# Sparse-attention decoder layer on eight cores: the scaling of the selected-block probabilities moves from VectorE to GpSimd

## The chip, the cores and the metric

The kernel runs on eight cores of one Trainium2 chip. Each core computes 128 of the 1024 token rows, and every core runs the same program on its own inputs; nothing is exchanged between cores. The metric is the device time of the slowest core in microseconds. The engines are called PE (TensorE; PEld is its weight load), DVE (VectorE), ACT (ScalarE), POOL (GpSimd) and SP (SyncE, which issues the DMAs here).

## The reference, cut to what matters

The layer is: norm, one wide input projection, retention, sparse attention, a gated mix of the two, output projection, norm, feed-forward network, norm, an embedding gate. The change touches the sparse attention, whose three branches (compressed, selected, window) are separate softmaxes, each multiplied by its own gate and summed:

```python
p_c = masked_softmax(s_c, valid_c)
o_c = jnp.einsum('bghtn,bgne->bghte', p_c, v_cmp.astype(jnp.float32))
...
p_s = masked_softmax(s_s, valid_sel)
o_s = jnp.einsum('bghtk,bgtke->bghte', p_s, v_g.astype(jnp.float32))
...
return gf[0] * o_c + gf[1] * o_s + gf[2] * o_w
```

There are 16 heads, 16 blocks of 64 keys, and 16 blocks are selected, so the selected branch sees all 1024 keys at or before the row. Everything is float32.

## The kernel before, in words

Five classes run one after the other on every engine: `NormAndKeySums`, `OwnRetention`, `KeysAndValues`, `Attention` and `Tail`. Matrix products of float32 quality are made of three matmuls on high and low parts (`mm3`, L302 to L306). Weights are streamed by SP into a ring of stages; ACT makes the high part of each unit (`split_high`, L285) and DVE the low part (`split_low`, L293), four units ahead of PE.

`Attention` handles the heads in 8 pairs. For each head the probabilities of all three branches lie side by side in one tile `E` (in the profile `probs`): 640 window columns, 128 compressed ones, 1024 selected ones. There are two such tiles, used in turn by the pairs. There are 9 rounds, 0 to 8. Round r makes scores and exponentials of pair r and, beside them, transposes and adds up the values of pair r-1; three units of gate weights are multiplied in each of the rounds 0 to 7. The order of steps on PE, DVE and ACT is written out by hand:

```python
PE_ROUND = "S0 t0 t1 r0 i0 u0 S1 t2 a0 a1 S2 t3 a2 t4 u1 t5 a3 t6 a4 S3 u2 a5 a6".split()
DVE_ROUND = "B0 y0 l0 l1 B1 y1 l2 m0 B2 l3 l4 m1 w0 w1 l5 n0 l6 n1 B3 w2 g0 m2 n2".split()
ACT_ROUND = "h0 h1 w0 X0 h2 e0 X1 h3 h4 o0 w1 w2 h5 e1 h6 o1 X2 Z0 Z1 e2 f0 o2 X3".split()
```

What the letters mean (capitals belong to pair r, small ones to pair r-1 or to the gate weights):

- PE: S0 to S3 are scores (window and compressed keys of the two heads, then selected keys of the two). t0 to t6 transpose the probabilities in seven batches of two blocks (L1317): t0, t1 are window blocks, t2 is a window block and the compressed one, t3 to t6 are the selected blocks. a0 to a6 multiply the transposed batches with the values (L1329, L1330). u0 to u2 are gate projections. i0 and r0 occur in the last round alone and turn the finished gates and the gated retention (L1361).
- DVE: B adds the position bias and takes the minimum (L1241). y is the step that the change touches. l0 to l6 make the low part of a transposed batch (L1254). w makes low parts of weights (L293). g adds up two halves of the output (L1260), m and n belong to the last round (L1269 to L1276).
- ACT: X is the exponential with its sum (L1191), h copies a transposed batch out as its high part (L1203), Z scales the window probabilities by gate over total (L1198), w is the high part of a weight unit (L285), e turns gate columns into tanh values (L1218) and, for the first gate, saves the raw values too (L1216), f copies half of the output.

Who waits for whom: t(i) waits until l(i-2) is done; a(i) waits for l(i); h(i) waits for a(i-2). t2 also waits for the scaled compressed block (`c_cmp`), t3 for both scaled selected rows (`c_sel`, L1311, L1312).

POOL has no written-out order. It runs a loop over the pairs (L1158): first any `sigmoid(n)` that is due (L1150, and for the first two gates products into `gn_row`, L1155), then after the window exponentials the inverse of their sums (L1165), the weights (L1168), and the scaling of the compressed block (L1172). In the iteration of pair 0 it then multiplies `gn_row` with the retention output (L1177) and increments `gained`. The e step of ACT for the first gate waits for that:

```python
if gate == RG:
    act.wait_ge(self.gained, 1)
    nc.scalar.activation(self.raw[:, cols], K.ps[:, self.GATE_BANK, :], ACT.Copy)
```

After the loop POOL runs the last sigmoid, for which i0 on PE waits (`sig_made`, L1346), and two products for the tail (L1539, L1541). The sigmoids stand in the iterations of pairs 2, 3, 4, 6 and 7 and behind the loop; the L1155 products belong to those of pair 3 (two of them) and pair 6 (one).

Of the kernel before, what the change touches and what calls it, by code (L numbers as in the profile page):

```python
# [18 lines left out]
ALU = mybir.AluOpType  # L19
# [4 lines left out]
SEQ, DM = 1024, 1024  # L24
# [284 lines left out]
def units_of(S, name):  # L309

    starts = sorted(S.U.at.values()) + [S.n]
    a = S.U.at[name]
    return a, starts[starts.index(a) + 1]
# [21 lines left out]
def flat(ap):  # L335
    return ap.rearrange("p a n -> p (a n)")
# [5 lines left out]
class NormAndKeySums:  # L342
# [38 lines left out]
    def gpsimd(self, pool):  # L381
        nc, K = self.nc, self.K
        nc.gpsimd.memset(K.power[:, 0:8], -0.5).then_inc(self.one, 1)
        nc.gpsimd.memset(K.power[:, 8:16], -1.0).then_inc(self.one, 1)
        pool.wait_ge(self.one, 2)
        for t in range(NT):
            c = slice(t, t + 1)
            pool.wait_ge(self.squared, t + 1)
            nc.gpsimd.tensor_scalar(self.ss[:, c], self.ss[:, c], 1.0 / DM, EPS, ALU.mult, ALU.add).then_inc(self.mean_made, 1)
            pool.wait_ge(self.mean_made, t + 1)  # L390
            nc.gpsimd.tensor_tensor(self.rstd[:, c], self.ss[:, c], K.power[:, 0:1], ALU.pow).then_inc(self.rstd_made, 1)
# [645 lines left out]
CMP, SEL, WIN = 0, 1, 2  # L1037
E_WIN, E_CMP, E_SEL = 0, WKEYS, WKEYS + P
# [25 lines left out]
class Attention:  # L1064
# [71 lines left out]
    def gpsimd(self, pool):  # L1136
        nc, K = self.nc, self.K
        pool.wait_ge(K.S.used, units_of(K.S, "kw")[1])
        for e in self.E:
            nc.gpsimd.memset(e[:, :, E_CMP + NB:E_SEL], 0.0).then_inc(self.zeroed, 1)  # L1140
        pool.wait_ge(K.kv_masked, 1)
        self.factors = 1
        slots = lambda t, slot: t[:, slot, CMP::2, :]

        def sigmoid(n):

            gate, half = divmod(n, 2)
            sig = self.sig[:, gate, halves[half]]
            pool.wait_ge(K.gate_out, n + 1)
            nc.gpsimd.tensor_scalar(sig, sig, 0.5, 0.5, ALU.mult, ALU.add).then_inc(self.sig_made, 1)  # L1150
            if half and gate in (RG, MA):
                for factor in [self.raw[:], self.sig[:, RG, :]] if gate == RG else [self.sig[:, MA, :]]:
                    pool.wait_ge(self.sig_made, n + 1)
                    pool.wait_ge(self.gained, self.factors)
                    nc.gpsimd.tensor_tensor(K.gn_row[:], K.gn_row[:], factor, ALU.mult).then_inc(self.gained, 1)  # L1155
                    self.factors += 1

        for pair in range(PAIRS):  # L1158
            slot = pair % 2
            for n in range(len(GATES)):  # L1160
                if pair == GATE_ROUND[n] + 1:
                    sigmoid(n)

            pool.wait_ge(self.e_win, 2 * pair + 2)
            nc.gpsimd.tensor_tensor(slots(self.inv, slot), slots(self.total, slot),  # L1165
                                    K.power[:, 8:12].rearrange("p (b h) -> p b h", h=2), ALU.pow).then_inc(self.i_win, 1)
            pool.wait_ge(self.i_win, pair + 1)
            nc.gpsimd.tensor_tensor(slots(self.weight, slot), slots(self.inv, slot),  # L1168
                                    self.gates[:, CMP::2, 2 * pair:2 * pair + 2], ALU.mult).then_inc(self.w_win, 1)
            pool.wait_ge(self.w_win, pair + 1)  # L1170
            e = self.E[slot][:, :, E_CMP:E_CMP + NB]
            nc.gpsimd.tensor_tensor(e, e, self.weight[:, slot, CMP, :].unsqueeze(2).to_broadcast([P, 2, NB]), ALU.mult)\  # L1172
                .then_inc(self.c_cmp, 1)
            if pair == 0:
                pool.wait_ge(self.gn_landed, 16)
                pool.wait_ge(K.o_normed, RH)
                nc.gpsimd.tensor_tensor(K.gn_row[:], K.gn_row[:], flat(K.o[:]), ALU.mult).then_inc(self.gained, 1)  # L1177
        sigmoid(len(GATES) - 1)
        K.tail_products(pool)
# [45 lines left out]
    def vector(self, dve):  # L1225
        nc, K, S = self.nc, self.K, self.K.S

        def take(step, n, pair):
            slot = pair % 2
            e = self.E[slot]  # L1230
            if step == "B":

                hh, br = SCORES[n]
                dve.wait_ge(self.s_win if br == WIN else self.s_sel, 2 * pair + hh + 1)
                if pair == 0:
                    dve.wait_ge(*((self.d_win, 32) if br == WIN else (self.d_sel, 16)))
                nc.vector.nop(nofuse=True)
                parts = (((WIN, E_WIN, WKEYS, self.ps_win[:, 0:WKEYS], self.dwin), (CMP, E_CMP, NB, self.ps_win[:, WKEYS:self.WC], self.dcmp))
                         if br == WIN else ((SEL, E_SEL, SEQ, self.ps_sel, self.dsel),))
                for b, a, size, src, d in parts:  # L1240
                    m = nc.vector.tensor_tensor_reduce(e[:, hh, a:a + size], src, d[:], SLOPE[2 * pair + hh], 3e38,  # L1241
                                                       ALU.add, ALU.min, self.least[:, slot, b, hh:hh + 1])
                m.then_inc(self.b_win if br == WIN else self.b_sel, 1)
            elif step == "y":
                dve.wait_ge(self.e_sel, 2 * pair + n + 1)
                nc.vector.reciprocal(self.inv[:, slot, SEL, n:n + 1], self.total[:, slot, SEL, n:n + 1]).then_inc(self.i_sel, 1)
                dve.wait_ge(self.i_sel, 2 * pair + n + 1)
                sel = e[:, n, E_SEL:E_SEL + SEQ]
                nc.vector.tensor_scalar(sel, sel, self.inv[:, slot, SEL, n:n + 1],  # L1249
                                        self.gates[:, SEL, 2 * pair + n:2 * pair + n + 1], ALU.mult, ALU.mult).then_inc(self.c_sel, 1)  # L1250
            elif step == "l":
                i = self.nth(pair, n)
                dve.wait_ge(self.high, i + 1)
                nc.vector.tensor_tensor(self.t_lo[:, i % 2, :], K.ps[:, 4 + i % 2, :], self.t_hi[:, i % 2, :].bitcast(F32), ALU.subtract)\  # L1254
                    .then_inc(self.low, 1)
            elif step == "g":
                dve.wait_ge(self.o_low_out, pair + 1)
                for hh in range(2):
                    cols = slice(hh * P, (hh + 1) * P)
                    nc.vector.tensor_tensor(K.nsa_t[hh * DV:(hh + 1) * DV, pair, :], self.O[0:DV, cols], self.o_low[:, cols], ALU.add)\  # L1260
                        .then_inc(K.folded, 1)
            elif step == "w":
                S.split_low(dve, S.U.at[GATES[0]] + n + S.PAIRS)
            elif step == "m":
                part = MIX_PARTS[n]
                mix, banks = K.nsa_t[:, part, :], lambda b: K.ps[:, b:b + 2, :].rearrange("p b (k n) -> p (b k) n", n=P)[:, part, :]
                dve.wait_ge(K.folded, 2 * part.stop)
                dve.wait_ge(self.sig_turned, 1)
                nc.vector.tensor_tensor(mix, mix, banks(self.SIG_BANK), ALU.mult).then_inc(self.mixed, 1)  # L1269
                dve.wait_ge(self.ret_turned, 1)  # L1270
                dve.wait_ge(self.mixed, 2 * n + 1)
                nc.vector.tensor_tensor(mix, mix, banks(self.RET_BANK), ALU.add).then_inc(self.mixed, 1)
            elif step == "n":
                part = MIX_PARTS[n]
                dve.wait_ge(self.m_high, n + 1)
                nc.vector.tensor_tensor(K.t_lo[:, part, :], K.nsa_t[:, part, :], K.t_hi[:, part, :].bitcast(F32), ALU.subtract)\  # L1276
                    .then_inc(K.m_low, 1)
        self.rounds(DVE_ROUND, take, DVE_FIRST)

    def tensor(self, pe):  # L1280
# [500 lines left out]
```

## Time and profile before

| | |
|---|---|
| median of 3 runs | 559.32 us |
| all three runs | 556.81, 559.32, 571.93 us |
| span of the profiled execution, slowest core (core 3) | 545.7 us |
| spans of the eight cores | 539.6 to 545.7 us |
| the profiled execution's own time | not given beside the page; only its span is |
| busy in the span: PE, DVE, ACT, POOL | 92%, 64%, 59%, 12% |

The span runs from the first to the last instruction of a core; the time of a run also holds what lies around that. The median stands 13.6 us over the span of the profiled execution. Busy time is the time in which an engine runs at least one instruction; waiting is not busy. The attention rounds lie at about 283 to 411 us of the span on core 3.

### The profile page before, as it was taken

How to read it: one execution, taken by the hardware profiler on the slowest of the kernel's cores; microseconds unless marked ns; L12 is line 12 of the kernel's file. 1: busy time of each engine (PE TensorE's matmuls, PEld its weight loads, DVE VectorE, ACT ScalarE, POOL GpSimd, SP SyncE). 2: the span in 40 equal slices, each digit the busy share in tenths (PEclk: the TensorE clock that was granted, in tenths of full speed). 3: DMA queues.
4: the chain of work that ended last, by engine and by line, in shares of the span. 5: the costliest groups of instructions: out<-in, count | busy, mean ns of one | idle time of the engine just before them, and what ended most of it. 6: DMA issues, size and time to landing. Idle time of an engine off the chain costs nothing.

```text
span 545.7 us, 7246 instructions; the slowest of 8 cores (539.6 to 545.7 us)
## 1 busy us (share of the span) xinstructions
PE 503.6 (92%) x2676; PEld 424.9 (78%) x2676; DVE 350.0 (64%) x527; ACT 322.8 (59%) x514; POOL 66.6 (12%) x83
## 2 busy tenths in 40 slices
PE   0899999999799999999989999999967899999986
PEld 0688888898589988898867888878955578888865
DVE  1746075256574400000378999999988799999986
ACT  4734063245552533511489888888847498888874
POOL 2200000110001000000152241031131510000001
PEclk9999999999999999959999999999999899999999
DMA  7920000096885321000172323793215999999981
GB/s 212 326 92 32 1 1 1 0 284 226 247 213 210 107 78 39 1 0 1 27 271 82 112 78 117 204 342 113 85 40 171 308 346 336 313 331 345 319 306 38
DMA packets 26659, 86.70 MB, mean 159 GB/s; under 512 B 3872, under 2 KB 4512, under 8 KB 26528
## 3 DMA queue, kind: packets, MB, share of 16 engines
q1 hardware_dynamic: 26624, 86.24, 48.7%
q8 instruction: 21, 0.34, 0.3%
q14 instruction: 14, 0.11, 0.1%
HBM read 85.71 MB, written 0.52 MB: 158 GB/s over the span
## 4 chain that ended last, share of the span: by engine, by line
PE 68%; DVE 12%; DMA 8%; ACT 7%; issue 3%; SPq 1%; POOL 1%; ACTq 0%; DVEq 0%; POOLq 0%
PE ps L304 19%; PE ps L306 18%; PE ps L305 18%; DMA stage<-in_weights 5%; DVE w_lo L293 5%; PE ps L1317 3%; PE ps L993 3%; ACT w_hi L285 3%; DMA x_norm<-in_x 2%; DVE probs_t_lo L1254 2%; DVE probs L1241 2%; PE ps L1329 2%; PE ps L1330 1%; PE ps L1001 1%; DVE probs L1249 1%
## 5 line engine op out<-in xcount | busy, mean ns | idle before, releaser
L293 DVE TENSOR_TENSOR w_lo<-stage,w_hi 128x1024 fp32r<-128x1024 f32 (+2 forms) x146 | 179.3, 1257 | 65.5 <-ACT w_hi L285 63.3
L285 ACT ACTIVATE w_hi<-stage 128x1024 fp32r<-128x1024 f32 (+2 forms) x146 | 149.4, 1046 | 40.5 <-PE ps L306 27.3
L304 PE MATMUL ps<-w_hi,h_hi 128*128 128x512 f32 (+3 forms) x176 | 64.0, 364 | 4.8 <-DVE w_lo L293 4.5
L306 PE MATMUL ps<-w_hi,h_lo 128*128 128x512 f32 (+3 forms) x176 | 62.3, 354 | 0.0
L305 PE MATMUL ps<-w_lo,h_hi 128*128 128x512 f32 (+3 forms) x176 | 62.2, 354 | 0.0
L304 PE MATMUL ps<-w_hi,own_t_hi 128*128 128x512 f32 x120 | 48.5, 404 | 3.8 <-DVE w_lo L293 3.1
L305 PE MATMUL ps<-w_lo,own_t_hi 128*128 128x512 f32 x120 | 47.3, 394 | 0.0
L306 PE MATMUL ps<-w_hi,own_t_lo 128*128 128x512 f32 x120 | 47.2, 393 | 0.0
L1203 ACT ACTIVATE probs_t_hi<-ps 128x512 fp32r<-128x512 f32 x56 | 32.4, 596 | 16.8 <-PE ps L1330 10.9
L304 PEld LDWEIGHTS ps<-w_hi,h_hi 128*128 128x128 f32 x176 | 33.6, 191 | 9.7 <-DVE w_lo L293 4.6
L1254 DVE TENSOR_TENSOR probs_t_lo<-ps,probs_t_hi 128x512 fp32r<-128x512 f32 x56 | 36.9, 683 | 3.1 <-ACT probs_t_hi L1203 2.8
L1317 PE MATMUL ps<-ident,probs 128*128 128x128 f32 x224 | 32.6, 274 | 5.8 <-DVE probs_t_lo L1254 4.1
L1191 ACT ACTIVATE probs<-probs,least 128x640 f32<-128x640 f32 (+2 forms) x48 | 36.8, 771 | 1.0 <-DVE least L1241 0.9
L306 PEld LDWEIGHTS ps<-w_hi,h_lo 128*128 128x128 f32 x176 | 33.4, 190 | 4.7
L305 PEld LDWEIGHTS ps<-w_lo,h_hi 128*128 128x128 f32 x176 | 33.7, 191 | 3.5
L304 PE MATMUL ps<-h_hi,w_hi 128*128 128x512 f32 (+2 forms) x96 | 36.1, 376 | 0.0
L305 PE MATMUL ps<-h_lo,w_hi 128*128 128x512 f32 (+2 forms) x96 | 35.7, 372 | 0.0
L306 PE MATMUL ps<-h_hi,w_lo 128*128 128x512 f32 (+2 forms) x96 | 35.6, 371 | 0.0
L1317 PEld LDWEIGHTS ps<-ident,probs 128*128 128x128 f32 x224 | 25.4, 140 | 9.3 <-issue 4.9
L304 PEld LDWEIGHTS ps<-w_hi,own_t_hi 128*128 128x128 f32 x120 | 22.8, 190 | 11.8 <-DVE w_lo L293 4.3
L306 PEld LDWEIGHTS ps<-w_hi,own_t_lo 128*128 128x128 f32 x120 | 22.8, 190 | 5.0
L305 PEld LDWEIGHTS ps<-w_lo,own_t_hi 128*128 128x128 f32 x120 | 22.8, 190 | 4.3
(212 smaller groups left out, 1012.6 us busy)
## 6 DMA issues: line engine op xcount, KB each, us to landing
stage<-in_weights SPq DMA_DIRECT2D x140, 512.0 KB, 10.5
x_norm<-in_x SPq DMA_DIRECT2D x8, 512.0 KB, 10.4
stage<-in_weights SPq DMA_DIRECT2D x4, 304.0 KB, 4.6
w1k<-in_w_k SPq DMA_DIRECT2D x1, 1152.0 KB, 8.9
stage<-in_weights SPq DMA_DIRECT2D x2, 384.0 KB, 5.2
dmat<-in_consts SPq DMA_DIRECT2D x1, 512.0 KB, 6.0
w1v<-in_w_v SPq DMA_DIRECT2D x1, 512.0 KB, 8.9
d_sel<-in_consts SPq DMA_DIRECT2D x1, 512.0 KB, 5.7
```

What stands on the lines that cost most here:

```text
L285: self.nc.scalar.activation(self.hi[u % self.PAIRS][:, 0:self.U.width(u)], self.stage(u), ACT.Copy)\
L293: self.nc.vector.tensor_tensor(self.lo[u % self.PAIRS][:, 0:w], self.stage(u), self.hi[u % self.PAIRS][:, 0:w].bitcast(F32), ALU.subtract)\
L304: nc.tensor.matmul(out, a[0], b[0], start=start, stop=False)
L305: nc.tensor.matmul(out, a[0], b[1], start=False, stop=False)
L306: return nc.tensor.matmul(out, a[1], b[0], start=False, stop=stop)
L993: m = nc.tensor.matmul(self.hid_k, self.w1k[:, l, :], self.kc[:, :, l:l + CMP_STRIDE * (CMPN - 1) + 1:CMP_STRIDE], start=(l == 0), stop=(l ...
L1191: m = nc.scalar.activation(e[:, hh, a:a + size], e[:, hh, a:a + size], ACT.Exp, bias=self.least[:, slot, b, hh:hh + 1], scale=-1.0, accum_ ...
L1203: nc.scalar.activation(self.t_hi[:, i % 2, :], K.ps[:, 4 + i % 2, :], ACT.Copy).then_inc(self.high, 1)
L1241: m = nc.vector.tensor_tensor_reduce(e[:, hh, a:a + size], src, d[:], SLOPE[2 * pair + hh], 3e38, ALU.add, ALU.min, self.least[:, slot, b, ...
L1254: nc.vector.tensor_tensor(self.t_lo[:, i % 2, :], K.ps[:, 4 + i % 2, :], self.t_hi[:, i % 2, :].bitcast(F32), ALU.subtract)\
L1317: m = nc.tensor.transpose(K.ps[:, 4 + i % 2, col:col + P], self.E[pair % 2][:, hh, a:a + P], K.ident[:])
L1329: nc.tensor.matmul(self.O, v, self.t_hi[:, i % 2, cols], start=(n == 0 and c == 0), stop=False)
```

## The change

Both heads' scaling of the selected probabilities, one instruction of 128x1024 elements each (the two factors, inverse total and gate, are one value for each row), is taken out of DVE's step y and put into POOL's loop, behind the scaling of the compressed block. The reciprocal stays on DVE. POOL waits for it on `i_sel`, and increments `c_sel`, on which t3 of PE waits, as DVE did.

```diff
@@ -1171,6 +1171,11 @@
             e = self.E[slot][:, :, E_CMP:E_CMP + NB]
             nc.gpsimd.tensor_tensor(e, e, self.weight[:, slot, CMP, :].unsqueeze(2).to_broadcast([P, 2, NB]), ALU.mult)\
                 .then_inc(self.c_cmp, 1)
+            for n in range(2):
+                pool.wait_ge(self.i_sel, 2 * pair + n + 1)
+                sel = self.E[slot][:, n, E_SEL:E_SEL + SEQ]
+                nc.gpsimd.tensor_scalar(sel, sel, self.inv[:, slot, SEL, n:n + 1],
+                                        self.gates[:, SEL, 2 * pair + n:2 * pair + n + 1], ALU.mult, ALU.mult).then_inc(self.c_sel, 1)
             if pair == 0:
                 pool.wait_ge(self.gn_landed, 16)
                 pool.wait_ge(K.o_normed, RH)
@@ -1244,10 +1249,6 @@
             elif step == "y":
                 dve.wait_ge(self.e_sel, 2 * pair + n + 1)
                 nc.vector.reciprocal(self.inv[:, slot, SEL, n:n + 1], self.total[:, slot, SEL, n:n + 1]).then_inc(self.i_sel, 1)
-                dve.wait_ge(self.i_sel, 2 * pair + n + 1)
-                sel = e[:, n, E_SEL:E_SEL + SEQ]
-                nc.vector.tensor_scalar(sel, sel, self.inv[:, slot, SEL, n:n + 1],
-                                        self.gates[:, SEL, 2 * pair + n:2 * pair + n + 1], ALU.mult, ALU.mult).then_inc(self.c_sel, 1)
             elif step == "l":
                 i = self.nth(pair, n)
                 dve.wait_ge(self.high, i + 1)
```

## Rows read from the trace of the kernel before

**Rows 1.** Busy time in the attention rounds (PE, PEld, DVE, ACT, POOL us; clock; DMA share, GB/s):
```profile
283.00:411.00 128.00, 120.93 (x764) 105.35 (x765) 117.64 (x219) 104.78 (x200) 30.91 (x33) 1.00 0.39 128
```
**Rows 2.** What PE waited for there (us in total, times, longest):
```profile
PE ps L1317 <- DVE probs_t_lo L1254: 4.1, 5, 1.7
PE ps L1329 <- DVE probs_t_lo L1254: 2.3, 5, 0.6
```
**Rows 3.** The moved instruction, all 16 (durations in ns, first and last start):
```profile
L1249 DVE TENSOR_SCALAR probs<-probs,inv_total,branch_gate x16: 811/814/2316, 284.3 to 399.6; 128x1024 f32<-128x1024 f32 x16
```
**Rows 4.** POOL's timeline (start us, us, line, operation; in brackets idle before):
```profile
109.14 1.04 POOL L620 CAST own_hi<-h_hi 128x1024 fp32r<-128x1024 f32 x1
331.69 0.62 POOL L1150 TENSOR_SCALAR gates<-gates 128x512 f32<-128x512 f32 x1 [6.60 <-ACT gates L1218]
11.03 0.19 POOL L389 TENSOR_SCALAR ss<-ss 128x1 f32<-128x1 f32 x1 [0.94 <-ACT h_lo L398]
313.23 2.41 POOL L1155 TENSOR_TENSOR gn_row<-gn_row,rg_raw 128x1024 f32<-128x1024 f32 x1
```
**Rows 5.** Round 1: POOL, DVE and ACT timelines around L1177 and step e:
```profile
281.81 2.37 POOL L1177 TENSOR_TENSOR gn_row<-gn_row,ret_o 128x1024 f32<-128x1024 f32 x1
287.83 0.16 DVE L1246 RECIPROCAL inv_total<-total 128x1 f32<-128x1 f32 x1
289.60 0.59 ACT L1216 ACTIVATE rg_raw<-ps 128x512 f32<-128x512 f32 x1
```
**Rows 6.** The chain of waits, the same round (start us, us, what):
```profile
289.71 0.48 ACT rg_raw L1216
```
**Rows 7.** PE's timeline, the idle times in rounds 2, 3, 5 and 6:
```profile
304.10 0.63 PE L1317 MATMUL ps<-ident,probs 128*128 128x128 f32 x4 [0.28 <-DVE probs_t_lo L1254]
320.30 0.63 PE L1317 MATMUL ps<-ident,probs 128*128 128x128 f32 x4 [0.65 <-DVE probs_t_lo L1254]
362.08 0.39 PE L1329 MATMUL ps<-probs_t_hi,v_sel 128*128 128x256 f32 x1 [0.60 <-DVE probs_t_lo L1254]
368.08 0.63 PE L1317 MATMUL ps<-ident,probs 128*128 128x128 f32 x4 [0.28 <-DVE probs_t_lo L1254]
```
**Rows 8.** Low parts of weights beside POOL's products (DVE, POOL and PE timelines):
```profile
356.75 4.67 DVE L293 TENSOR_TENSOR w_lo<-stage,w_hi 128x1024 fp32r<-128x1024 f32 x2
357.08 3.25 POOL L1155 TENSOR_TENSOR gn_row<-gn_row,gates 128x1024 f32<-128x1024 f32 x1
325.90 2.35 DVE L293 TENSOR_TENSOR w_lo<-stage,w_hi 128x1024 fp32r<-128x1024 f32 x2
328.77 0.68 DVE L1254 TENSOR_TENSOR probs_t_lo<-ps,probs_t_hi 128x512 fp32r<-128x512 f32 x1
330.94 0.28 PE L1329 MATMUL ps<-probs_t_hi,v_sel 128*128 128x256 f32 x1
```
**Rows 9.** Step Z of round 3 (ACT timeline):
```profile
329.58 1.54 ACT L1198 ACTIVATE probs<-probs,weight 128x640 f32<-128x640 f32 x2
```
**Rows 10.** Round 4: DVE's second y and PE's t3:
```profile
337.26 0.16 DVE L1246 RECIPROCAL inv_total<-total 128x1 f32<-128x1 f32 x1
338.48 0.60 PE L1317 MATMUL ps<-ident,probs 128*128 128x128 f32 x4
```
**Rows 11.** The last round: ACT, DVE and PE timelines:
```profile
396.29 1.09 ACT L1203 ACTIVATE probs_t_hi<-ps 128x512 fp32r<-128x512 f32 x2
396.00 2.32 DVE L1249 TENSOR_SCALAR probs<-probs,inv_total,branch_gate 128x1024 f32<-128x1024 f32 x1
401.01 0.68 DVE L1254 TENSOR_TENSOR probs_t_lo<-ps,probs_t_hi 128x512 fp32r<-128x512 f32 x1
396.29 1.04 PE L1361 MATMUL ps<-ident,gates 128*128 128x128 f32 x8
399.06 0.63 PE L1317 MATMUL ps<-ident,probs 128*128 128x128 f32 x4 [1.73 <-DVE probs_t_lo L1254]
```
**Rows 12.** The tail (busy time as in Rows 1):
```profile
440.00:480.00 40.00, 39.85 (x181) 32.63 (x181) 37.36 (x36) 33.42 (x36) 0.52 (x1) 1.00 1.00 329
```

## The prediction

> **What bounds the kernel now.** I read first the busy times of the attention rounds, the only place that the change touches, then what PE waits for there, then the timelines of PE, DVE, ACT and POOL beside each other, round by round.
>
> In the 128.0 us of the rounds PE is busy for 120.9, DVE for 117.6, ACT for 104.8, POOL for 30.9 [rows 1]. So PE is nearly full, DVE close behind, and POOL has room. PE is idle for 7.1 us in all, and 4.1 + 2.3 of them end on DVE's low parts of transposed batches [rows 2]. Freeing DVE can give back no more than these 6.4 us, however much work leaves it: the moved instruction takes 0.81 us in the median, 16 times [rows 3], 13 us in all, but most of that lies under a busy PE. What counts is then, round by round, which waits of PE get shorter, and which new ones come from POOL's order.
>
> **The price on POOL.** No row has this form (one tensor, two factors for each row) on POOL. Nearest is the sigmoid: 512 columns, one tensor, two operations, 0.62 us; the same kind on one column is 0.19, so 0.43 more for 511 columns, and 1024 columns would take 0.19 + 2 x 0.43 = 1.05 us. The cast of 1024 columns took 1.04. From above the two-tensor product of 1024 columns bounds it, 2.41 [rows 4]. Below 1.04 I see no row. I take 1.05, the row of the same kind, and keep 1.04 and 2.41 for the range. The GPSIMD Engine Reference of the Trainium skill (section on performance versus the Vector engine) gives a best case of about 1.8 cycles for an element of a tight loop, at 1.2 GHz; an estimate from that would be 1.5 us, and the sum below about 3 us more. The row of 0.62 us for 512 columns is below what that figure makes of it (0.77 us), so the trace speaks for the cheaper price. POOL begins about 0.1 us after its releaser, and PE 0.03 after POOL's end.
>
> **Round 1: a new wait, +1.9 us.** POOL's loop for pair 0 now waits for both reciprocals of pair 0, and these come in round 1. Behind that stands the product L1177, which was done at 281.81 + 2.37 = 284.2. The second reciprocal ends at 287.83 + 0.16 = 288.0, the second scaling then at 289.1, L1177 at 291.5. But ACT wants `gained` for step e at 289.60 [rows 5]. It is held for 1.9 us, and behind it the window exponentials of head 1, h3, h4, on DVE l3 and l4. The chain that ended last runs through just this L1216 [rows 6], so I pass the whole delay on: +1.9.
>
> **Rounds 2 to 7: t2 and the stalls of the weights.** PE waits at t2 for l0 0.28 us in round 2, 0.65 in round 3, 0.28 in round 6 [rows 7]. l0 stands on DVE right behind the first y, so 0.81 us less in front of it removes all three: -0.28, -0.65, -0.28.
>
> The product L1155 and DVE's L293, both with two inputs in SBUF, do not run at once here: beside L1155 two L293 took 4.67 us instead of 2.35 [rows 8], and PE then stood for 0.60 at 362.08 [rows 7]. The SBUF page of the Trainium skill (its section on the doors) calls this an exclusive lock on a shared pair of ports; by that, and the trace agrees, what matters is which instructions meet. The new scalings meet none of L293: behind each y come l, B, S-dependent work, whose second input is in PSUM. But L1155 moves, since its sigmoid comes behind the two scalings of the pair before. In round 5 it goes (-0.60) and arrives in round 6 at about 370.5, some 3 us before DVE's w steps, clear of them. In round 3 two of them arrive at about 322.7 to 327.6, where they were at 313.2 to 319.0, and now they meet w0 and w1 (2.35 us undisturbed at 325.90 [rows 8]): I take the 2.3 us of the disturbed pair (4.67 less 2.35). Behind them l6 ended at 328.77 + 0.68 = 329.45, and PE came to a6 at 330.94 [rows 8], 1.5 us of slack, so 0.8 remain: +0.8. The weights of pair 3 come from POOL behind these products, at about 330 less the 0.65; Z wants them at 329.58 less 0.65 [rows 9]. That is up to 1 us late on ACT, and PE, itself 0.8 late by then, does not see it; I cost it at nothing, and at 1 us if that cover is gone.
>
> **t3.** It needs the second scaling. In round 4 the reciprocal ends at 337.42, so POOL is done at 337.42 + 0.1 + 1.05 = 338.57, PE starts t3 at 338.48 [rows 10]: +0.1. In rounds 1, 5 and 7 the same sum leaves 0.2 us, in 2, 3 and 6 more, as y comes earlier there. The cover is PE's S2, 1.4 us. In steady rounds the waiting POOL blocks only the chain of the next pair's weights, which ACT wants 6 us later.
>
> **Last round, +1.6 us.** Now POOL's last sigmoid comes behind both scalings of pair 7, and i0 on PE wants it before t2. h0 and h1 end at 397.4 (396.29 + 1.09), l1 at 398.1, the second reciprocal at 398.3, the scaling at 399.4, the sigmoid (0.62) at 400.1, the eight transposes of i0 at 401.0, where t2 started at 399.06. In return DVE doesn't stand at its scaling, which took 2.32 beside POOL's tail product [rows 11], and the second one not either. l2 started at 401.01; now t2, a0 and h2 put it at 402.6: +1.6.
>
> **The tail** takes over the shift: PE is busy for 39.85 of 40 us there with DMA full [rows 12], and the stream's room comes free as PE uses it.
>
> Sum: 1.9 - 0.28 - 0.65 + 0.8 - 0.60 - 0.28 + 0.1 + 1.6 = +2.6 us on a span of 545.7. The runs' median is 559.32, 13.6 above the span, and I add the difference to it: **562 us**. What a measurement can tell here is about 2%, 11 us.
>
> **Rivals.**
> - *POOL is dear* (ends slower). If the factor-by-row form runs like the two-tensor row, 2.41 us, each scaling costs 1.36 more. In the six rounds from 2 to 7 t3 waits for it: 1.36 less the cover of 0.2 in 5 and 7, all of it in 4, about 0.8 in 2, 3 and 6 (0.6, 0.8, 1.0), 6 in all; the wait in round 1 grows by 1.4, the last round by 1.4, round 3 by 1.5 through Z. That is 10.3 more than the forecast: 572.2, 2.3% above. It passes 2% (570.5) from a price of about 2.2. For it: no row with factors by row of this width. Against: same operations at 0.62 for 512. Chance 0.15.
> - *DVE was what bound it*: if all idle times of PE that end on DVE go, and the delays in rounds 1 and 8 find slack, -6.4: 553. For it: DVE busy 92% of the rounds. Against: PE ran round 4 with no idle time at all. Chance 0.09.
> - *No effect*: ACT catches up in rounds 2 and 3 on what it lost in round 1, and the gains and losses of the rest cancel: 559.3 - 0.28 - 0.65 + 0.8 - 0.88 + 0.1 + 1.6 = 560.0. For it: ACT is busy for 82% only. Against: the wait is handed on to DVE and PE within the round. Chance 0.13.
> - The forecast, 561.9, said as 562, with its own range 560 to 565: chance 0.6. The rest, 0.03, is for what no row shows.
>
> The range goes from below the no-effect case, with half of the DVE rival in it, to near the dear price: 556 to 571. Slower by over 2% is most of the dear case, 0.10; faster by over 2% needs 548, more than PE's idle time on DVE, 0.02; the same 0.88.
>
> **What would show it.** In the trace after: L1249's successor on POOL at about 1.05 us (well above 1.5 is the first rival). L1177 at about 289.1 and ACT idle for 1.9 us before L1216, released by POOL: if that idle time is absent, the round 1 step is wrong. No idle time of PE at t2 in rounds 2, 3 and 6. L293 of 2.3 us or more longer in round 3, none in round 5. In the last round, i0 released by POOL and t2 about 1.9 us later. PE idle before t3 on POOL at most 0.1 us a round. The forecast falls with a PE that shows new idle time before t3 in each round, or with rounds shorter in steady state.

## The result, and the profile after

The changed kernel takes 561.25 us (median of 4 runs, 560.61 to 561.81) where the kernel before took 558.32 (median of 4, 556.81 to 571.93): ratio 1.0072, 95% interval 1.0045 to 1.0098. It is 4 us slower, within 2% and clear of noise. Some executions run several per cent longer, with a lower clock on the cores of one die (here most likely the 571.93; the other three of before have the median 557.32), and the ratios leave them out, as the rounds below leave out cores that were held to it there. Forecast were 562 us, and +2.6 us on before.

The whole spans of the two profiled executions, 545.7 and 558.8 us, must not be set against each other. Busy times and clock in a stretch of the tail (PE, PEld, DVE, ACT, POOL; granted clock; DMA share, GB/s), first of before:

```profile
480.00:520.00 40.00, 40.00 (x183) 33.07 (x182) 37.03 (x35) 32.51 (x35) 0.00 (x0) 1.00 1.00 331
```

and of after:

```profile
480.00:520.00 40.00, 40.00 (x158) 33.29 (x157) 32.49 (x30) 28.62 (x30) 0.00 (x0) 0.81 0.99 332
```

PE is full in both, but in the same 40 us it got through 183 matmuls at a granted clock of 1.00 and only 158 at 0.81. On every core of before the clock there was 1.00, and on every core of after 0.81. The change did not do this: on another chip the changed kernel got through 183 matmuls at 1.00 in the same 40 us and took 550 us, where before took 546 (below). So what follows is read from the attention rounds alone. I measure them on each core from POOL's first inverse of sums (L1165) to its first instruction of the norm behind the mix (L1427, L1428 in the changed kernel). POOL's timeline (start us, duration), before:

```profile
279.25 1.02 POOL L1165 TENSOR_TENSOR inv_total<-total,power 128x4 f32<-128x4 f32 x1 [3.12 <-ACT probs L1191]
386.45 1.01 POOL L1165 TENSOR_TENSOR inv_total<-total,power 128x4 f32<-128x4 f32 x1 [9.84 <-ACT probs L1191]
420.90 0.95 POOL L1427 TENSOR_SCALAR n_mix_ss<-n_mix_ss 128x1 f32<-128x1 f32 x1 [20.37 <-ACT squares L1387]
```

and after:

```profile
276.88 1.02 POOL L1165 TENSOR_TENSOR inv_total<-total,power 128x4 f32<-128x4 f32 x1 [3.12 <-ACT probs L1196]
291.65 1.03 POOL L1165 TENSOR_TENSOR inv_total<-total,power 128x4 f32<-128x4 f32 x1 [2.39 <-ACT probs L1196]
384.38 1.01 POOL L1165 TENSOR_TENSOR inv_total<-total,power 128x4 f32<-128x4 f32 x1
422.25 0.71 POOL L1428 TENSOR_SCALAR n_mix_ss<-n_mix_ss 128x1 f32<-128x1 f32 x1 [19.59 <-ACT squares L1388]
```

The rounds took 141.65 us before and 145.37 after: +3.7, nearly all of the 4 us. The eight cores of before lie within 141.63 and 141.71, so tenths can be trusted here. Six cores of after took 145.4 to 146.1, but cores 3 and 7 only 144.1. The marks cut the sum in three: from the first to the second L1165 (round 1) after took 14.77 where before had 12.64, +2.1. From there to the last, before 94.6 and after 92.7, -1.8. From the last to the norm, before 34.45 and after 37.87, +3.4.

**Round 1.** Timelines of POOL and ACT after:

```profile
285.73 1.19 POOL L1177 TENSOR_SCALAR probs<-probs,inv_total,branch_gate 128x1024 f32<-128x1024 f32 x1 [2.48 <-DVE inv_total L1251]
286.89 2.37 POOL L1182 TENSOR_TENSOR gn_row<-gn_row,ret_o 128x1024 f32<-128x1024 f32 x1
289.35 0.60 ACT L1221 ACTIVATE rg_raw<-ps 128x512 f32<-128x512 f32 x1 [2.01 <-POOL gn_row L1182]
```

The product that stood at 281.81 in [rows 5] is now the third thing behind the reciprocals, and ACT waits 2.01 us for it.

**The moved instruction**, and what PE waits for in the rounds (total us, times, longest):

```profile
L1177 POOL TENSOR_SCALAR probs<-probs,inv_total,branch_gate x16: 1192/1202/1227, 282.0 to 396.1; 128x1024 f32<-128x1024 f32 x16
```

```profile
PE ps L1362 <- POOL gates L1150: 3.8, 1, 3.8
PE ps L1330 <- DVE probs_t_lo L1255: 2.6, 5, 0.6
PE ps L1318 <- DVE probs_t_lo L1255: 1.5, 2, 0.8
PE ps L1318 <- ACT probs L1203: 1.4, 1, 1.4
PE ps L304 <- ACT gates L1223: 1.2, 1, 1.2
```

It takes 1.20 us on POOL, where DVE did it in 0.81 [rows 3]. PE does not wait for it once in this list; its weight loads do, 1.4 us in 7 times, with no idle time of PE behind them. PE waits for POOL's last sigmoid (3.8 us) and, in round 1, for ACT's late gate columns (1.2).

**The last round.** PE's timeline on core 4 and, of the same execution, on core 3:

```profile
397.92 1.97 PE L1362 MATMUL ps<-ident,gates 128*128 128x128 f32 x8 [3.77 <-POOL gates L1150]
399.68 1.06 PE L1318 MATMUL ps<-ident,probs 128*128 128x128 f32 x4
```

```profile
395.55 1.09 PE L1362 MATMUL ps<-ident,gates 128*128 128x128 f32 x8 [3.77 <-POOL gates L1150]
396.48 0.60 PE L1318 MATMUL ps<-ident,probs 128*128 128x128 f32 x4
```

Both stood for 3.77 us. Behind that the same eight transposes took 1.97 us on core 4 and 1.09 on core 3. The clock says why (as above, core 4, then core 3):

```profile
398.00:400.00 2.00, 2.00 (x10) 2.00 (x11) 0.00 (x0) 0.00 (x0) 2.00 (x1) 0.50 0.03 8
```

```profile
396.00:398.00 2.00, 2.00 (x20) 2.00 (x19) 0.00 (x0) 0.34 (x1) 1.92 (x2) 1.00 0.03 8
```

Core 4 was granted 0.50, the lower level of 1.2 GHz, core 3 the full 2.4 GHz.

### The profile page after: what moved, and what is told of

It reads as the page before. It is cut to its first block, busy times and chain, and to the rows that moved or that the text cites. A ratio compares the mean times of both kernels' runs of the same rounds, so it can differ in the third digit from the quotient of the medians.

```text
span 558.8 us, 7246 instructions; the slowest of 8 cores (553.7 to 558.8 us)
## 1 busy us (share of the span) xinstructions
PE 519.8 (93%) x2676; PEld 439.7 (79%) x2676; DVE 337.0 (60%) x511; ACT 323.9 (58%) x514; POOL 85.5 (15%) x99
## 4 chain that ended last, share of the span: by engine, by line
PE 78%; DVE 6%; ACT 6%; POOL 4%; issue 3%; DMA 2%; SPq 1%; ACTq 0%; POOLq 0%; DVEq 0%
PE ps L304 22%; PE ps L306 21%; PE ps L305 21%; PE ps L1318 3%; PE ps L993 3%; DMA x_norm<-in_x 2%; DVE w_lo L293 2%; PE ps L1330 2%; PE ps L1331 2%; PE ps L1001 1%; ACT w_hi L285 1%; POOL probs L1177 1%; POOL gn_row L1155 1%; PE ps L522 1%; ACT probs L1196 1%
## 5 line engine op out<-in xcount | busy, mean ns | idle before, releaser
L285 ACT ACTIVATE w_hi<-stage 128x1024 fp32r<-128x1024 f32 (+2 forms) x146 | 150.5, 1045 | 47.4 <-PE ps L306 36.0
L304 PE MATMUL ps<-w_hi,own_t_hi 128*128 128x512 f32 x120 | 52.1, 434 | 2.9 <-DVE w_lo L293 2.8
L306 PE MATMUL ps<-w_hi,own_t_lo 128*128 128x512 f32 x120 | 50.8, 423 | 0.0
L305 PE MATMUL ps<-w_lo,own_t_hi 128*128 128x512 f32 x120 | 50.7, 423 | 0.0
L304 PEld LDWEIGHTS ps<-w_hi,own_t_hi 128*128 128x128 f32 x120 | 25.3, 211 | 10.9 <-DVE w_lo L293 3.7
L1177 POOL TENSOR_SCALAR probs<-probs,inv_total,branch_gate 128x1024 f32<-128x1024 f32 x16 | 19.3, 1204 | 67.3 <-DVE inv_total L1251 67.3
L306 PEld LDWEIGHTS ps<-w_hi,own_t_lo 128*128 128x128 f32 x120 | 25.2, 210 | 5.4
```

Of the source, the lines that this page charges most:

```text
L285: self.nc.scalar.activation(self.hi[u % self.PAIRS][:, 0:self.U.width(u)], self.stage(u), ACT.Copy)\
L304: nc.tensor.matmul(out, a[0], b[0], start=start, stop=False)
L305: nc.tensor.matmul(out, a[0], b[1], start=False, stop=False)
L306: return nc.tensor.matmul(out, a[1], b[0], start=False, stop=stop)
L1177: nc.gpsimd.tensor_scalar(sel, sel, self.inv[:, slot, SEL, n:n + 1], self.gates[:, SEL, 2 * pair + n:2 * pair + n + 1], ALU.mult, ALU.mult ...
```

## The experiments

Their ratios are to runs of the kernel before on the same chip; before took 545.8 to 546.6 us beside the first and the last group. "Rounds" is the stretch defined above, median over the cores. The second group (product late, sigmoid late, dear, no scaling) has no ratio; its rounds are compared.

| kernel | ratio, 95% interval | rounds, us | against after |
|---|---|---|---|
| before | 1 | 141.7 | -3.7 |
| after, run again | 1.0062 (1.0040 to 1.0084) | 145.6 | |
| product of pair 0 first | 1.0016 (0.9994 to 1.0038) | 143.2 | -2.2 |
| last sigmoid first | 0.9970 (0.9950 to 0.9991) | 140.4 | -5.0 |
| both moves | 0.9955 (0.9931 to 0.9980) | 138.2 | -7.2 |
| all products first | 0.9944 (0.9919 to 0.9969) | 138.4 | -7.0 |
| head 0 only on POOL | 0.9942 (0.9919 to 0.9966) | 138.6 | -6.8 |
| no scaling at all | | 138.4 | -7.0 |
| before, product late | | 143.6 | |
| before, sigmoid late | | 144.8 | |
| dear scaling | | 150.5 | +5.1 |
| all products first, dear | 1.0010 (0.9979 to 1.0041) | 142.1 | -3.3 |
| fillers on PE | 1.0022 (0.9996 to 1.0048) | 143.7 | -1.7 |

The last column is against 145.4, the first group of cores of after.

### The change again

The changed kernel, unchanged.

> The changed kernel again, unchanged, beside the others on one chip. Theory: attention rounds of 144.1 us on cores that keep the clock and 145.4 where it falls; ratio to before 1.005 to 1.010 as measured first. The tail's clock is that of the chip, so where the kernel before takes 546 us, this one takes 549 to 550. Rival (part of the first ratio came from the tail's clock, not from the rounds): ratio under 1.004.

Ratio 1.0062, 550.46 us. Here seven cores fell to the lower clock before the gates' transposes (1.97 us for eight), and the rounds took 145.2 to 145.9 on all eight. No core shows 144.1: core 6 had the full clock at the gates' transposes (1.09 us) but 0.50 in the 3.2 us behind them, and had lost 1.4 us already in round 1. The rival falls: the loss is in the rounds, and nothing of it hangs on the tail's clock.

### Pair 0's product ahead of the scalings

```diff
+            if pair == 0:
+                pool.wait_ge(self.gn_landed, 16)
+                pool.wait_ge(K.o_normed, RH)
+                nc.gpsimd.tensor_tensor(K.gn_row[:], K.gn_row[:], flat(K.o[:]), ALU.mult).then_inc(self.gained, 1)
             for n in range(2):
                 pool.wait_ge(self.i_sel, 2 * pair + n + 1)
...
-            if pair == 0:
...
```

> The changed kernel, with one thing moved: in the iteration of pair 0, POOL's product with the retention output stands ahead of the two scalings again. Theory (the loss comes from two places in POOL's order): ACT no longer stands before step e of round 1, the first pitch of POOL's window weights goes from 14.8 back to about 12.6 us, and the time falls by 2.0 us from the changed kernel's 561.3: 0.35% above before. Rival (the loss is the dearer and later scaling itself, 1.2 us instead of 0.8, in every round): nothing but that one idle time moves, later rounds take the gain back, within 0.5 us of the changed kernel.

The first pitch is 12.65 us again (12.64 before), the six behind it are those of after's core 4 to 0.05 us, and the rounds take 143.2 to 143.3 on the five cores whose clock had fallen before the gates' transposes, 2.2 less than 145.4 (141.6 to 142.4 on the other three). The loss of round 1 is this one product's place. The rival, that later rounds make it good, falls.

### The same loss without the change

```diff
                 pool.wait_ge(K.o_normed, RH)
+                pool.wait_ge(self.c_sel, 2)
                 nc.gpsimd.tensor_tensor(K.gn_row[:], K.gn_row[:], flat(K.o[:]), ALU.mult).then_inc(self.gained, 1)
```

> The kernel before (scalings on DVE), with one wait added: POOL's product with the retention output waits until both scalings of pair 0 are done. Theory: this alone makes the loss of round 1. The product starts at about 288.9 instead of 281.8 and ends at 291.3, ACT stands 1.7 us before step e: +1.7 us on before, ratio 1.003. Rival (ACT has slack there and makes it good by round 3): within 0.5 us of before.

ACT's timeline, core 2:

```profile
286.07 0.60 ACT L1217 ACTIVATE rg_raw<-ps 128x512 f32<-128x512 f32 x1 [1.76 <-POOL gn_row L1178]
```

ACT stands 1.76 us, the first pitch is 14.52, and the rounds take 143.6 on six cores, 1.9 more than before's 141.7. The wait is passed on whole, 1.9 for 1.76.

### The last sigmoid ahead of the scalings

```diff
+            if pair == PAIRS - 1:
+                sigmoid(len(GATES) - 1)
             for n in range(2):
                 pool.wait_ge(self.i_sel, 2 * pair + n + 1)
...
-        sigmoid(len(GATES) - 1)
         K.tail_products(pool)
```

> The changed kernel, with POOL's last sigmoid ahead of the two scalings of pair 7. Theory: PE does its eight transposes of the gates without the idle time of 3.8 us before them, its granted clock stays at 1.00 there on all cores, t2 starts when l0 is done, and the time falls by 2.5 to 3.5 us from 561.3 (1.6 us by the order, the rest by the clock). Rival (the dearer scaling is the loss): PE then waits for the last scaling at t3 instead, and less than 1 us comes back.

PE turns the gates at once and at the full clock, core 4:

```profile
389.54 1.04 PE L1363 MATMUL ps<-ident,gn_row 128*128 128x128 f32 x8
390.41 1.04 PE L1363 MATMUL ps<-ident,gates 128*128 128x128 f32 x8
```

The rounds fall to 140.4, by 5.0 us instead of 2.5 to 3.5. The place was right and its price was too low, since I had set it against before and not against what the last round could be without the scaling on DVE: from the last L1165 to the norm this kernel takes 32.85 us, before 34.45. A gain of 1.6 us had lain under the loss.

### The same loss without the change

```diff
+        pool.wait_ge(self.c_sel, 2 * PAIRS)
         sigmoid(len(GATES) - 1)
```

> The kernel before, with one wait added: POOL's last sigmoid waits until both scalings of pair 7 are done on DVE. Theory: PE stands about 4 us before the transposes of the gates, its clock drops to the lower level on most cores, and t2 comes 2 to 3 us late: +2.5 us on before, ratio 1.0045. Rival (that place is harmless, the loss of the last round is POOL's dear scaling): within 0.7 us of before.

PE's timeline, core 0:

```profile
394.94 1.97 PE L1362 MATMUL ps<-ident,gates 128*128 128x128 f32 x8 [3.44 <-POOL gates L1150]
```

PE stands 3.44 us, the clock falls, the rounds take 144.8: +3.1, with POOL scaling nothing. The rival falls.

### Fillers for PE

```diff
                 if step == "i":
+                    pe.wait_ge(K.gate_out, len(GATES))
+                    for _ in range(16):
+                        nc.tensor.matmul(K.ps[:, self.GATE_BANK, :], K.own_hi[:, 0, :], K.own_hi[:, 0:4, :], start=True, stop=True)
                     pe.wait_ge(self.sig_made, len(GATES))
```

> The changed kernel, with 16 matmuls of 512 columns put on PE between the two turns of the last round (into the gate bank, once the last gate is read out; their result is not used). They fill the 3.8 us in which PE waits for POOL's last sigmoid. Theory (where the clock fell, it fell because PE stood there, and that cost 1.3 to 2 us of the last round): the granted clock stays at 1.00 through the wait on all cores, and the attention rounds take 144.1 us on all of them, as on the two cores that kept their clock, not 145.4. Rival (the clock falls by itself, or the fillers delay the turn as much as they save): 145 us or more on most cores.

PE's timeline, then its clock in the 2 us in which it turns the gates (core 4):

```profile
391.65 3.90 PE L1349 MATMUL ps<-own_hi 128*128 128x512 f32 x16
```

```profile
396.00:398.00 2.00, 2.00 (x20) 2.00 (x19) 0.00 (x0) 0.24 (x1) 1.94 (x1) 1.00 0.00 0
```

The order is that of after, POOL is as late as before, and only PE has something to do meanwhile. The rounds take 143.7 on seven cores and 144.06 on the eighth, where 144.1 was expected; of the 1.7 us, 0.9 are in the eight transposes and 0.5 in the four behind them. So of the 5.0 us that the sigmoid's place costs, 1.7 are the clock, and 3.3 the order itself.

### All products first

```diff
+        def scale_selected(pair):
+            slot = pair % 2
+            for n in range(2):
+                pool.wait_ge(self.i_sel, 2 * pair + n + 1)
...
         for pair in range(PAIRS):
             slot = pair % 2
             for n in range(len(GATES)):
                 if pair == GATE_ROUND[n] + 1:
                     sigmoid(n)
+            if pair:
+                scale_selected(pair - 1)
...
         sigmoid(len(GATES) - 1)
+        scale_selected(PAIRS - 1)
```

> The changed kernel, with the scalings of each pair taken behind all sigmoids and products that are due, so that POOL does all else at the times of the kernel before. Theory: both losses go and the gains at t2 in rounds 2, 3 and 6 stay (0.28 + 0.65 + 0.28); the products meet the weights' low parts where they met them before, so the 0.60 us of round 5 comes back. Time 1 to 2 us below before, ratio 0.997. Rival (the dearer scaling is the loss): above before, ratio 1.003 or more, with idle time of PE before t3 in most rounds.

It is faster than both kernels: 0.9944, 542.87 us beside 545.76, 3.0 us below before. The rounds take 138.4. What PE waits for in them (core 3):

```profile
PE ps L1336 <- DVE probs_t_lo L1261: 2.3, 5, 0.6
PE ps L1324 <- DVE probs_t_lo L1261: 1.2, 2, 0.8
PE ps L1324 <- POOL probs L1163: 0.3, 1, 0.3
```

POOL's scaling is waited for once, 0.3 us, in the last round. The gain is larger than the 1 to 2 us expected. The last round gives 1.4 of it, and the rest is at t2. PE's timeline around t2 of round 3, of before (where it waits, [rows 7]) and of this kernel, both on core 3:

```profile
319.37 0.28 PE L306 MATMUL ps<-kw_hi,nq_split_lo 96*128 96x192 f32 x1
320.30 0.63 PE L1317 MATMUL ps<-ident,probs 128*128 128x128 f32 x4 [0.65 <-DVE probs_t_lo L1254]
```

```profile
315.08 0.28 PE L306 MATMUL ps<-kw_hi,nq_split_lo 96*128 96x192 f32 x1
315.20 0.60 PE L1324 MATMUL ps<-ident,probs 128*128 128x128 f32 x4
```

From start to start it is 0.93 us with the wait and 0.12 without it, so the wait cost 0.8 us and not the 0.65 that stand as idle: the matmul before it is shown for 0.28 us, though the next one can start 0.12 behind its start. The three waits, shown as 0.28, 0.65 and 0.28, cost 0.46, 0.80 and 0.48 us by the matmul starts, 1.7 in all.

### No scaling at all

```diff
-            for n in range(2):
-                pool.wait_ge(self.i_sel, 2 * pair + n + 1)
...
                 nc.vector.reciprocal(self.inv[:, slot, SEL, n:n + 1], self.total[:, slot, SEL, n:n + 1])
-                    .then_inc(self.i_sel, 1)
+                    .then_inc(self.c_sel, 1)
```

> The kernel before without the scaling of the selected rows on any engine (that part of the computation is left out; the reciprocal stays and releases t3). It bounds what freeing DVE can give. Theory: PE bounds the rounds, so only its idle times behind the scaling go: 0.28, 0.65, 0.28, and about 2 in the last round: -2 to -3.5 us, ratio 0.994 to 0.996. Rival (DVE bounds the rounds, 92% busy): -6 us or more, ratio 0.989 or less.

138.4 us on all eight cores, the same as with all products first. So the move gives all that leaving the work out gives, 3.3 us, once its order is right, and taking this work off DVE can give no more: DVE did not bound the rounds. The rival (-6 us) falls.

### Head 0 only

The order of all products first; POOL scales head 0, DVE head 1 in its second y, with a semaphore of its own that t3 waits for too.

> As the kernel with all products first, but only the first head's selected row is scaled on POOL; the second, for which t3 waits last, stays on DVE. Theory: t2's gains come from the first head's alone, so it takes the same time as with both on POOL within 0.5 us. Rival (t3 waits for the dear second scaling): 1 us or more faster than with both on POOL.

138.6 us, ratio 0.9942: the same. The second scaling is not what t3 is short of.

### Both moves at once

The two diffs above together.

> The changed kernel with both moves at once: pair 0's product and the last sigmoid ahead of the scalings; the other sigmoids and the products of rounds 3 and 6 stay behind them. It prices the prediction's term for the products that move in round 3 (+0.8). Theory of the prediction: attention rounds 0.8 us longer than with all products first (138.4), 139.2. Rival (DVE's freed time hides that too): 138.3, the sum of the two single moves, and the same time as with all products first.

138.2 us: the two moves add up (2.2 and 5.0), and that is the time of all products first, as the rival had it, though not for the rival's reason. The L1155 products, still late in rounds 3 and 6, do what I had said. After, DVE and PE in round 3 (core 4), and ACT behind them:

```profile
323.96 4.59 DVE L293 TENSOR_TENSOR w_lo<-stage,w_hi 128x1024 fp32r<-128x1024 f32 x2
```

```profile
329.21 0.38 PE L1330 MATMUL ps<-probs_t_hi,v_sel 128*128 128x256 f32 x1 [0.52 <-DVE probs_t_lo L1255]
```

```profile
329.75 1.56 ACT L1203 ACTIVATE probs<-probs,weight 128x640 f32<-128x640 f32 x2 [2.03 <-POOL weight L1168]
```

The pair of weight splits takes 4.59 us instead of 2.35 [rows 8], PE stands 0.52, and ACT stands 2.03 for the weights of step Z, where it did not stand before [rows 9]. What this costs PE is read from the starts of its rounds. The first transposes of rounds 3 and 4, with all products first (core 3):

```profile
311.93 1.04 PE L1324 MATMUL ps<-ident,probs 128*128 128x128 f32 x8
327.30 1.04 PE L1324 MATMUL ps<-ident,probs 128*128 128x128 f32 x8
```

and with both moves (core 4):

```profile
310.86 1.04 PE L1319 MATMUL ps<-ident,probs 128*128 128x128 f32 x8
327.16 1.06 PE L1319 MATMUL ps<-ident,probs 128*128 128x128 f32 x8
```

Round 3 is 15.37 us long in the one and 16.30 in the other, so the late products cost 0.93 there. Round 4 is 15.37 and 15.76, 0.4 more, which PE loses before its first scores of that round, most likely through ACT's late Z. Against that, round 5 is 16.38 with all products first, which keeps the stall of 0.60 that before has at 362.08 [rows 7], and 15.36 with both moves, 1.0 less; round 6 is 0.1 shorter and round 1 0.4 shorter, where three weight splits take 3.50 us instead of the 3.92 that they take beside a sigmoid of POOL's. Losses of 1.3 and gains of 1.5 cancel but for the 0.2 between 138.4 and 138.2.

### The dear scaling, in both orders

```diff
-                nc.gpsimd.tensor_scalar(sel, sel, self.inv[:, slot, SEL, n:n + 1],
-                                        self.gates[:, SEL, 2 * pair + n:2 * pair + n + 1], ALU.mult, ALU.mult).then_inc(self.c_sel, 1)
+                nc.gpsimd.tensor_tensor(sel, sel, self.inv[:, slot, SEL, n:n + 1].to_broadcast([P, SEQ]), ALU.mult).then_inc(self.c_sel, 1)
```

> The changed kernel, with each scaling made dear: a product of two tensors (the row and the inverse total repeated along it) in place of the one-tensor form; the gate factor is left out. Its price is 2.4 us by the product rows, 1.2 more than the 1.20 measured. This is the first rival of the prediction made real. Theory (the six t3 in rounds 2 to 7 wait for the second scaling, plus rounds 1, 3 and 8): 10 us above the changed kernel, ratio to before 1.025. Rival (PE is late enough at t3 to hide it): 3 us above the changed kernel, the doubled price seen in rounds 1 and 8 alone.

> All products first, with the dear scaling (a product of two tensors, 1.89 us instead of 1.20; the gate factor is left out). Theory (with the order repaired, only t3 and the last round still wait for the second scaling): rounds 1 and 8 lose nothing through ACT's step e and the turn of the gates, so of the 5.1 us that the dear form costs in the changed kernel about 3.5 remain: attention rounds of 142 us. Rival (the dear form is hidden once the order is repaired): under 139.5.

What PE waits for, first in the order of after (core 5), then with all products first (core 3), and the scaling itself:

```profile
PE ps L1361 <- POOL gates L1150: 4.4, 1, 4.4
PE ps L1317 <- POOL probs L1177: 3.1, 7, 0.5
PE ps L304 <- ACT gates L1222: 1.8, 1, 1.8
```

```profile
PE ps L1323 <- POOL probs L1163: 4.1, 8, 1.0
PE ps L1335 <- DVE probs_t_lo L1260: 1.5, 4, 0.6
```

```profile
L1177 POOL TENSOR_TENSOR probs<-probs,inv_total x16: 1892/1893/1897, 281.8 to 400.4; 128x1024 f32<-128x1024 f32 x16
```

This form takes 1.89 us, not the 2.4 that I expected from the products of two full rows, so it is dearer by 0.69. In the order of after the rounds take 150.5, 5.1 more: 7.4 us for each us of price. Both numbers expected for it (10 and 3) missed, the first because it priced the form too high; 7.4 for one is near the slope of the prediction's rival, 10.3 for 1.36. With all products first 3.7 of the 5.1 remain (142.1 against 138.4), as expected, and all of it shows as waiting at t3.

## Why the prediction was right or wrong

The time (562 for 561.25), the sign and the order of size (+2.6 for +4.0) came out, but the sum is right in part because terms of both signs were too small.

- **The price on POOL**: 1.20 us, said 1.05. The extrapolation from the row with constant factors left something out; whether it is the factor-by-row form wasn't tested. PE hid the difference: no wait at t3 is listed after, where I had +0.1 in round 4. The 1.5 us that I had estimated from the best case in the Trainium skill's GPSIMD Engine Reference (section on performance versus the Vector engine) are 0.3 too much for this instruction, so here the measurement decides.
- **Round 1**: +1.9 said, +2.1 measured (pitch 12.64 to 14.77). ACT idle 2.01 us where 1.9 was said. Shown from both sides, by moving the product in after and by delaying it in before (+1.9).
- **Rounds 2 to 7**: said -0.28 - 0.65 + 0.8 - 0.60 - 0.28 + 0.1 = -0.9, measured -1.8. Which waits go and which come was right; their sizes were not. I had priced waits by the idle time shown, and that is less than what they cost by the matmul starts. The three at t2 were 1.7 us and not 1.2. The stall of round 5 made its round longer by 1.0 and not 0.60. The late products cost 0.93 in round 3, near the +0.8 said, which I had worked out from ends and starts. And Z, which I had costed at nothing, most likely made round 4 longer by 0.4, of the 1 us that I had named if its cover were gone. The +0.1 at t3 did not come.
- **Last round**: said +1.6, measured +3.4 on core 4, whose clock fell, and with the fillers, which keep its clock, +1.8. The order of waits was right: PE stands before i0, released by POOL's sigmoid. The mis-sized term lacks 1.7 us for the clock. I had counted eight transposes at full clock behind a wait of nearly 4 us that I had worked out myself. After 3.77 us idle the granted clock was 0.50 on six of eight cores and 1.00 on two, so here it is a risk and no certainty. The Trainium skill, in TensorE: Matmul & The Clock Gate (section Why this matters for your kernels), asks for no long idle gaps of PE between bursts of matmuls, or the clock falls back to the lower level. The trace agrees on the six cores and not on the two.
- **The tail** passed the shift on: in after, run again, the ratio of whole runs, 1.0062, is 3.4 us, of 3.9 in the rounds.
- **The offset of 13.6 us** between span and median, which I added as it stood, was no fixed overhead. Beside the first group an execution of before with a slowest span of 544.2 us took 545.97, and the profiled execution of after took 560.61 with a span of 558.8: the overhead is 1.8 us in both. The rest is most likely the tail's clock, which both kernels then met on the first chip, so that adding it did no harm. The timed runs of before there show no clock of their own, so this is argued and not shown, and that the sum met the time of 561 to the microsecond is partly luck.
- **The rivals.** *POOL is dear* had the right slope (7.6 us said and 7.4 measured for each us of price) and the wrong premise. *DVE bounds the rounds* falls: without the scaling 3.3 us go, not 6.4. *No effect by catching up* falls: 1.76 us of waiting on ACT became 1.9 in the rounds.

What I did not see at all is that the good half of the change, 3.3 us, was far more than the 1.2 that my terms at t2 gave, since the last round gains 1.4 to 1.6 of them when DVE is rid of its two scalings, the first of which had run 2.32 us [rows 11] beside a product of POOL's. This gain was covered by the sigmoid's place.

## What to carry to other kernels

When work moves to an engine that runs one queue in order, its own time may be nothing and its place everything: here 16 instructions of 1.20 us cost nothing on POOL, and two that stood behind them cost 7 us. List what stands behind the new wait and who wants it; put the moved work behind all that has a reader soon, as soon as its own reader allows. Price a wait of PE from start to start of its matmuls, against the same place in a round without the wait, and not by the idle time shown. And where a change makes PE stand for some microseconds, look at the granted clock of the matmuls behind the wait, core by core.

## What the runs showed of the hardware

- After 3.77 us idle, PE's granted clock was 0.50 on six cores and 1.00 on two in one execution; in another it was 0.50 on seven of eight. After 3.44 us it was 0.50 too (core 0, sigmoid late). It cost 1.7 us of the round; eight transposes took 1.97 us instead of 1.04 to 1.09.
- On POOL 128x1024 float32 values by two factors for each row took 1.20 us, by one repeated factor read as a second tensor 1.89, by a full second tensor 2.41 [rows 4]. DVE took 0.81 for the first.
- A tail with PE full ran 183 matmuls in 40 us on one execution and 158 on another, at clocks of 1.00 and 0.81, with the same DMA rate (331 and 332 GB/s).
- Two weight splits on DVE took 4.59 us beside POOL's products of two tensors, and 2.35 alone [rows 8].
- A wait of PE shown as 0.65 us idle cost 0.8 from start to start, and a round with a stall shown as 0.60 was 1.0 longer than the same round without it.
